# Router logits on four column groups with a folding product, and the last tile's transposes in halves

## The edit

The router weights are padded from 16 to 32 columns per feature slice, the upper 16 set to zero by GpSimd. They become the stationary operand, the transposed tile moves (128 columns), and slice k writes the column group k mod 4: four partial sums of 32 rows each in one PSUM bank. VectorE copies them to SBUF (`part_out`), and one more product with a 0/1 matrix (`fold`, made from the identity) adds the four groups and brings tokens back to the partitions (`folded`). In the last tile the first half of the transposes, with the third tile's logits ahead of it, goes between the first four and the last four slices of the last projection; the second half follows the projection, and VectorE instead of ScalarE copies it. The last tile's `h2` rows are written behind the softmax instead of ahead of it. Two PSUM banks change roles.

```diff
--- before.py
+++ after.py
@@ -1762,10 +1762,14 @@
             H = HT[:, 1024:2048].rearrange("p (j n) -> p j n", j=2)
             HTE = HT[:, 2048:3072].rearrange("p (c n) -> p c n", c=8)
             YP = HT[:, 3072:4096]
-            wr = wab_[:, 0:KD * NE].rearrange("p (k e) -> p k e", k=KD)
+            wr32 = wab_[:, :].rearrange("p (k e) -> p k e", k=KD)
+            wr = wr32[:, :, 0:NE]
+            part_lg = R[4][:, 0:512].rearrange("p (t n) -> p t n", t=NT)
+            fold = R[4][:, 512:512 + NE]
             lg, posm = sa, G
             lg3, aff3, posm3 = (ap.rearrange("p (t e) -> p t e", t=NT) for ap in (lg, aff, posm))
-            names = ("late", "n2", "wr", "rstd", "low", "t_done", "t_evac", "lg_done", "lgm", "exp", "aff", "affT", "wrn", "keep", "pos", "sel")
+            names = ("late", "n2", "wr", "rstd", "low", "t_done", "t_evac", "lg_done", "lgm", "exp", "aff", "affT", "wrn", "keep", "pos", "sel",
+                     "wrz", "pl_done", "pl_out", "fold", "high")
             E6 = {n: sem("r_" + n) for n in names}
             names = ("xg", "xc", "selw", "st", "stc", "used", "half", "silu", "h", "tp_done", "tp_evac", "y", "o_done", "o_free")
             E7 = {n: sem("e_" + n) for n in names}
@@ -1873,6 +1877,8 @@
             def _(pool):
                 g = G_()
                 sub = nc.gpsimd.tensor_tensor
+                pool.wait_ge(E4["o_done"], 2 * len(PAIRS))
+                g(nc.gpsimd.memset(wr32[:, :, NE:32], 0.0), E6["wrz"])
                 for i in (2, 3):
                     slot, (sm, val) = w5[i]
                     w = slab(slot)
@@ -1964,45 +1970,69 @@
                     if u >= 4:
                         pe.wait_ge(out5, u - 3)
                     for k in range(KD):
+                        if u == 2 * NT - 1 and k == KD // 2:
+                            logits(t - 1)
+                            pe.wait_ge(out5, u)
+                            turn_half(t, 0)
                         m = pe.matmul(PS[u % 4][:, :], mT[:, k, t * P:(t + 1) * P], slab(slot)[:, k, :],
                                       start=(k == 0), stop=(k == KD - 1))
                     m.then_inc(m5, 1)
 
+                def turn_half(t, hf):
+                    if t:
+                        pe.wait_ge((E6["low"], E6["t_evac"])[hf], t)
+                    else:
+                        pe.wait_ge(merge5, KD)
+                    for k in range(4):
+                        m = pe.transpose(PS[4 + hf][:, k * P:(k + 1) * P], x3[:, t, (4 * hf + k) * P:(4 * hf + k + 1) * P], ident)
+                    m.then_inc(E6["t_done"], 1)
+
                 def turn_x(t):
 
                     pe.wait_ge(out5, 2 * t + 2)
                     for hf in range(2):
-                        if t:
-                            pe.wait_ge((E6["low"], E6["t_evac"])[hf], t)
-                        else:
-                            pe.wait_ge(merge5, KD)
-                        for k in range(4):
-                            m = pe.transpose(PS[4 + hf][:, k * P:(k + 1) * P], x3[:, t, (4 * hf + k) * P:(4 * hf + k + 1) * P], ident)
-                        m.then_inc(E6["t_done"], 1)
+                        turn_half(t, hf)
 
                 def logits(t):
                     if t == 0:
                         pe.wait_ge(E6["wrn"], 1)
+                        pe.wait_ge(E6["wrz"], 1)
+                    else:
+                        pe.wait_ge(E6["pl_out"], t)
                     pe.wait_ge(E6["low"], t + 1)
-                    pe.wait_ge(E6["t_evac"], t + 1)
                     for k in range(KD):
-                        m = pe.matmul(PS[6][:, t * NE:(t + 1) * NE], hT[:, k, t * P:(t + 1) * P], wr[:, k, :],
-                                      start=(k == 0), stop=(k == KD - 1))
-                    m.then_inc(E6["lg_done"], 1)
+                        if k == 4 and t < NT - 1:
+                            pe.wait_ge(E6["t_evac"], t + 1)
+                        elif k == 4:
+                            pe.wait_ge(E6["high"], 1)
+                        g = 32 * (k % 4)
+                        m = pe.matmul(PS[6][g:g + 32, 0:P], wr32[:, k, :], hT[:, k, t * P:(t + 1) * P], start=(k < 4), stop=(k >= 4))
+                    m.then_inc(E6["pl_done"], 1)
+
+                def folded(t):
+                    if t == 0:
+                        pe.wait_ge(E6["fold"], 1)
+                    pe.wait_ge(E6["pl_out"], t + 1)
+                    pe.matmul(PS[7][:, t * NE:(t + 1) * NE], part_lg[:, t, :], fold, start=True, stop=True).then_inc(E6["lg_done"], 1)
 
                 for t in range(NT):
                     out_proj(2 * t)
                     if t:
                         turn_x(t - 1)
+                    if t >= 2:
+                        folded(t - 2)
                     out_proj(2 * t + 1)
-                    if t:
+                    if 1 <= t < NT - 1:
                         logits(t - 1)
-                turn_x(NT - 1)
+                folded(NT - 2)
+                pe.wait_ge(out5, 2 * NT)
+                turn_half(NT - 1, 1)
                 logits(NT - 1)
+                folded(NT - 1)
                 pe.wait_ge(*clean[0])
                 pe.wait_ge(E6["aff"], 1)
                 for t in range(NT):
-                    m = pe.transpose(PS[7][0:NE, t * P:(t + 1) * P], aff3[:, t, :], ident)
+                    m = pe.transpose(PS[6][0:NE, t * P:(t + 1) * P], aff3[:, t, :], ident)
                 m.then_inc(E6["affT"], 1)
                 pe.wait_ge(E6["late"], 1)
                 warm_up(pe, WARM_ROUTER, PS[0][:, 0:P])
@@ -2170,9 +2200,10 @@
                 for t in range(NT):
                     act.wait_ge(out5, 2 * t + 2)
                     a(nc.scalar.activation(junk2, x3[:, t, :], ACT.Square, accum_out=stat[:, t:t + 1]))
-                    act.wait_ge(E6["t_done"], 2 * t + 2)
-                    a(nc.scalar.activation(hT[:, 4:8, t * P:(t + 1) * P], PS[5][:, :].rearrange("p (k n) -> p k n", k=4), ACT.Copy),
-                      E6["t_evac"])
+                    if t < NT - 1:
+                        act.wait_ge(E6["t_done"], 2 * t + 2)
+                        a(nc.scalar.activation(hT[:, 4:8, t * P:(t + 1) * P], PS[5][:, :].rearrange("p (k n) -> p k n", k=4), ACT.Copy),
+                          E6["t_evac"])
                     rsqrt(a, stat[:, 8 + t:9 + t], stat[:, t:t + 1], 1.0 / D, E6["rstd"])
                 act.wait_ge(*clean[0])
                 act.wait_ge(E6["lgm"], 1)
@@ -2314,17 +2345,41 @@
                 dve.wait_ge(E6["n2"], 16)
                 dve.wait_ge(E6["wr"], 16)
                 v(tt(wr, wr, bc(norm2c, NE), ALU.mult), E6["wrn"])
-                for t in range(NT):
-                    for n in range(2):
-                        u = 2 * t + n
-                        xs = x3[:, t, n * 512:(n + 1) * 512]
-                        dve.wait_ge(m5, u + 1)
-                        v(tt(xs, xs, PS[u % 4][:, :], ALU.add), out5)
+                v(nc.vector.reduce_sum(fold, ident.rearrange("p (j e) -> p e j", j=4)[:, 0:NE, :], AX), E6["fold"])
+
+                def add_half(u):
+                    xs = x3[:, u // 2, u % 2 * 512:(u % 2 + 1) * 512]
+                    dve.wait_ge(m5, u + 1)
+                    v(tt(xs, xs, PS[u % 4][:, :], ALU.add), out5)
+
+                def low_half(t):
                     dve.wait_ge(E6["t_done"], 2 * t + 1)
                     v(nc.vector.tensor_copy(hT[:, 0:4, t * P:(t + 1) * P], PS[4][:, :].rearrange("p (k n) -> p k n", k=4)), E6["low"])
+
+                def part_out(t):
+                    dve.wait_ge(E6["pl_done"], t + 1)
+                    v(nc.vector.tensor_copy(part_lg[:, t, :], PS[6][:, 0:P]), E6["pl_out"])
+
+                def rows_normed(t):
                     dve.wait_ge(E6["rstd"], t + 1)
                     v(nc.vector.scalar_tensor_tensor(h2[:, t, :], x3[:, t, :], stat[:, 8 + t:9 + t], n2row, ALU.mult, ALU.mult))
-                lps = PS[6][:, 0:64].rearrange("p (t e) -> p t e", t=NT)
+
+                for t in range(NT - 1):
+                    add_half(2 * t)
+                    add_half(2 * t + 1)
+                    if t:
+                        part_out(t - 1)
+                    low_half(t)
+                    rows_normed(t)
+                add_half(2 * NT - 2)
+                part_out(NT - 2)
+                low_half(NT - 1)
+                add_half(2 * NT - 1)
+                dve.wait_ge(E6["t_done"], 2 * NT)
+                v(nc.vector.tensor_copy(hT[:, 4:8, (NT - 1) * P:NT * P], PS[5][:, :].rearrange("p (k n) -> p k n", k=4)), E6["high"])
+                part_out(NT - 1)
+                dve.wait_ge(E6["rstd"], NT)
+                lps = PS[7][:, 0:64].rearrange("p (t e) -> p t e", t=NT)
                 dve.wait_ge(*clean[0])
                 dve.wait_ge(E6["lg_done"], NT)
                 v(tt(lg3, lps, bc(stat[:, 8:12], NE), ALU.mult))
@@ -2334,10 +2389,11 @@
                 v(nc.vector.reduce_sum(stat[:, 4:8], lg3, AX))
```

(3 more changed lines are left out.)

## What the kernel has to compute

```python
x = x + jnp.einsum('bsd,de->bse', merged, w_out[l])
h2 = rmsnorm(x, norm2_w[l])
# in expert_choice_ffn(h2, ...): 16 experts, cap = 64
logits = jnp.einsum('bsd,de->bse', h, w_router).astype(jnp.float32)
aff = jax.nn.softmax(logits, axis=-1)
top_val, top_idx = lax.top_k(jnp.swapaxes(aff, 1, 2), cap)
xs = jax.vmap(lambda hb, ib: hb[ib])(h, top_idx)
```

## The kernel as it stood

| | |
|---|---|
| median of three runs | 2213.69 us (2211.64 to 2214.29) |
| profiled execution, span | 2210.6 us |
| TensorE products busy | 2058.2 us (93%) |
| VectorE, ScalarE, GpSimd busy | 909.4, 481.9, 230.5 us |
| mean granted TensorE clock | 0.994 of full speed |
| granted clock 885 to 902, 902 to 908, 908 to 916, 916 to 930, 930 to 945 us | 1.00, 0.88, 0.50, 0.61, 1.00 |
| busy share of the DMA engines, 970 to 1000 us | 1.00, at 428 GB/s |

### Profiler output for the unedited kernel

One profiled execution on the slowest core, in us unless ns is written; L12 is line 12 of the kernel. 1 busy time (PEld: TensorE's weight loads), 2 busy tenths in 40 slices (PEclk: granted clock), 3 DMA queues, 4 the chain that ended last, 5 costly groups with the idle time before them and its releaser, 6 DMA issues. The chain is left out here.

```text
span 2210.6 us, 25071 instructions
## 1 busy us (share of the span) xinstructions
PE 2058.2 (93%) x10178; PEld 1109.5 (50%) x10178; DVE 909.4 (41%) x1539; ACT 481.9 (22%) x879; POOL 230.5 (10%) x163
## 2 busy tenths in 40 slices
PE   8999999999999999799998898989898978999998
PEld 5885554445666785443433333333332325864444
DVE  2447767874566752401010100101010104796964
ACT  2445655412222500100000000000000002232333
POOL 1330000302333030000000000000000003221000
PEclk9999999999999999899999999999999999999999
DMA  7220111034222334399999999999999996211111
GB/s 263 77 84 34 39 39 28 19 94 119 77 78 77 116 115 200 149 400 427 427 428 428 428 428 427 428 428 426 429 427 428 428 428 251 101 58 59 61 58 38
DMA packets 112797, 499.98 MB, mean 226 GB/s; under 512 B 23529, under 2 KB 51207, under 8 KB 87467
## 3 DMA queue, kind: packets, MB, share of 16 engines
q1 hardware_dynamic: 112683, 498.39, 56.1%
HBM read 494.62 MB, written 5.06 MB: 226 GB/s over the span
## 5 line engine op out<-in xcount | busy, mean ns | idle before, releaser
L2054 PE MATMUL PS<-R 128*64 128x512 f32 x1024 | 230.4, 597 | 33.1 <-DMA R<-w_up 25.7
L2054 PE MATMUL PS<-SL,R 128*64 128x512 f32 x1024 | 227.9, 595 | 26.1 <-DMA SL<-w_gate 16.7
L2368 DVE TENSOR_TENSOR HT<-HT,PS 128x512 f32<-128x512 f32 x32 | 20.6, 684 | 369.6 <-PE PS L2054 369.6
L2054 PEld LDWEIGHTS PS<-SL,R 128*64 128x64 f32 x1024 | 72.3, 137 | 179.1 <-issue 127.0
L2054 PEld LDWEIGHTS PS<-R 128*64 128x64 f32 x1024 | 70.0, 137 | 182.1 <-issue 125.7
L2373 DVE COPY HT<-PS 64x512 f32<-64x512 f32 x16 | 10.9, 683 | 303.5 <-PE PS L2084 303.5
L2083 PE MATMUL PS<-SL,HT 128*64 128x512 f32 x256 | 114.4, 594 | 13.5 <-ACT HT L2198 6.2
L2083 PE MATMUL PS<-R,HT 128*64 128x512 f32 x256 | 114.3, 594 | 12.4 <-ACT HT L2198 7.0
L1240 PE MATMUL PS<-HT,X 128*128 128x512 f32 x256 | 116.7, 603 | 3.0 <-DVE R L1574 1.6
L2084 PE MATMUL PS<-SL,HT 128*64 128x512 f32 x256 | 114.9, 596 | 0.0
L2084 PE MATMUL PS<-R,HT 128*64 128x512 f32 x256 | 114.8, 595 | 0.0
(11 more groups left out here) (487 smaller groups left out, 3497.8 us busy)
## 6 DMA issues: line engine op xcount, KB each, us to landing
R<-w_gate SPq DMA_DIRECT2D x32, 2048.0 KB, 35.4
SL<-w_gate SPq DMA_DIRECT2D x32, 2048.0 KB, 33.6
SL<-w_up SPq DMA_DIRECT2D x32, 2048.0 KB, 32.8
R<-w_up SPq DMA_DIRECT2D x32, 2048.0 KB, 32.8
SL<-w_down SPq DMA_DIRECT2D x31, 2048.0 KB, 35.4
R<-w_down SPq DMA_DIRECT2D x28, 2048.0 KB, 28.8
SL<-w_in SPq DMA_DIRECT2D x18, 2048.0 KB, 7.7
SL<-grow SPq DMA_DIRECT2D x32, 256.0 KB, 4.6
```

Source lines behind the costliest of these rows:

```text
L2054: m = pe.matmul(banks[n][half * CAP:(half + 1) * CAP, :], XC[x // 2 % 2][:, 2 * j + k, toks], w[:, k, (2 * half + n) * 512:(2 * half + n + ...
L2368: tt(H[:, j, :], SG[j], UB[j][:, :], ALU.mult).then_inc(E7["h"], 1)
```

## Timing with the edit

The kernel needs nearly the same time, 0.27% more.

The kernel after takes 2217.73 us (median of 20 runs, 2215.19 to 2219.45), the one before 2211.64 us (median of 20 runs, 2209.13 to 2215.55): ratio 1.0027, 95% interval 1.0021 to 1.0033. It is slower by 6.1 us. The profiled execution after spans 2215.8 us, that of before 2210.6.

What follows compares the result with a forecast made beforehand. TensorE was to set the router's pace until the last output projection, then a serial chain, then expert weight streaming. About 1.6 us saved in the last tile, with all else netting zero, gave 2212.1 us, range 2209.6 to 2214.2.

Steps and rivals of the forecast that it cites:

- The sum of -1.6 us: Whole kernel: last tile saves about 1.6 us, earlier router changes net zero, moved normalisation nothing; forecast 2212.1 us.
- the overlap behind the router: Behind the router, expert weights stream with DMA engines busy until about 1820 us; gains reach the end one for one.
- the chain: Serial work from behind the last output projection to the first expert; its gain was to shorten the kernel equally.
- From the end of the last projection to the softmax: Last tile, to the first softmax operation: 4.2 us counted after against 5.87 before, saving about 1.6 us.
- the stretch of the projections: Router, earlier tiles: 1.9 us saved on two tiles' logits; folds 0.5, third tile's logits 0.9, half transposes 0.5; net zero.
- The last normalisation: Router's last tile: 1.285 us of work moves into VectorE's 1.26 us wait for the transposed affinities; effect nothing.
- The way to end slower that was named: Router logits: quarters do not overlap, each tile stays at 1.85 us; plus 1.8 us, 2215.5 us; slower at all 0.03.

## Afterwards

### Why the prediction was wrong

The forecast was 2212.1 us (2209.6 to 2214.2), with a chance of 0.91 for a change within 0.2% and 0.03 for slower; measured were 2217.73 us, above the range, and a ratio of 1.0027. The sum of -1.6 us was taken from 2213.69 us, a median of three runs; over 20 runs the kernel before takes 2211.64 us, so that the base stood 2 us too high and made the miss look smaller than it is: 7.7 us in the change itself.

- **The main cause of the slowdown** is not in the router. The change adds twelve VectorE instructions, and in the traces an instruction at position 64 + 128 n of that stream starts about 0.35 us late where it stands right behind a wait that has just ended. The twelve put such a position on an add of the second block, a thousand microseconds behind the router. With twelve useless memsets in the kernel before, and nothing of the change, the time rose by 7.0 us (ratio 1.0032, 1.0019 to 1.0044), where the whole change cost 6.1; with eight more memsets in the changed kernel the add started on time again and the time fell by 6.8 us, back to that of the kernel before (2210.9 us).
- **How 0.35 us become 8.** In the second block a scalar operation of VectorE (TENSOR_SCALAR) of 0.43 us had started 0.28 us ahead of a GpSimd sum of 2.36 us; now it starts 0.07 us behind one and waits it out (2.57 us). Two more meet the next sums, TensorE idles 5.13 us waiting for VectorE, the granted clock falls to 1.2 GHz for 6.8 us, and a group of products takes 6.61 us in place of 3.62. With GpSimd's last five sums made on 8 of 256 columns and the rest left out, the late start remained and the loss was gone (2209.7 us). The Trainium skill, "SBUF — State Buffer", section "Who interferes with whom", says that VectorE and GpSimd share a pair of ports that the first to issue holds for its whole instruction, and that `tensor_scalar` can need it; the trace agrees: 2.57 us where the sum came first, 0.43 us where the scalar operation did, and 0.69 us, no more than elsewhere, for an add with one operand in PSUM that started 0.24 us behind a sum.
- **The step that failed** is the overlap behind the router: "whatever the chain gains to reach the end one for one", with every later stage put at nothing. It was argued from the stage right behind the router, where the expert weights stream with the DMA engines busy. The experts passed on about 1.7 us of the 2.65 us gained: TensorE's group ahead of the trouble began 3.17 us earlier than before, 1.46 us of that from ahead of the change. But the stage behind the experts was not read. There three engines hand work to each other within tenths of a microsecond, and a kernel with other instruction counts does not run through it in the same way. That stage lost 8.33 us (88.17 in place of 79.84).
- **The terms of the sum were right in kind, and small.** From the end of the last projection to the softmax 4.2 us were forecast and 3.96 measured, against 5.87 before. For the stretch of the projections no net change was forecast; measured were 60.72 us in place of 61.13, as a tile's logits on four column groups took 0.64 us where 0.9 us was estimated, and 1.85 before. From the first projection to the first expert product the change saved 2.65 us, where 1.6 was forecast.
- **The last normalisation was placed rightly.** Moved behind the softmax, it was to vanish in VectorE's wait for the transposed affinities. From the first softmax operation to the first round of max the kernel took 3.26 us in place of 3.17.
- **The way to end slower that was named** (column groups that do not overlap, 2215.5 us) was not the one. At the pace of the projections (0.44 us for 512 columns) an instruction of 128 columns would take 0.11 us by estimate, and 64 of them 7 us one behind the other; they took 2.8 us.
- **What stays open.** With eight memsets more in the changed kernel, and so without this loss, the router's 2.65 us should show against the kernel before; the interval of the ratio, 0.9992 to 1.001, excludes all of it and neither shows nor rules out half. One sum still met a scalar operation there, and the stage took 1.08 us more than before, and the experts took 0.3 to 1.5 us more in the profiles with the new router than in those with the old (900.54 to 901.20 against 899.73 and 900.28); whether that is more than spread was not tried.

### What to carry to other kernels

A change of a few microseconds can alter the order in which engines meet in what follows, and its instruction count alone can do so; before its worth is summed up, the later stages must be looked at for places where two engines pass each other by tenths of a microsecond. Where VectorE's scalar operations run beside long GpSimd sums, as here 0.43 us beside 2.36 us, the order decides what the scalar operation takes. Fixing that order by a wait would be the remedy to try; no run here tried it. And to tell a change's own effect from such a shift, add as many useless instructions to the same engine in the kernel before, counting its waits too: here that reproduced the slowdown by itself.

### What the runs showed of the hardware

- VectorE starts an instruction late at some positions of its stream, all of the form 64 + 128 n (64, 192, 1600, 1728, 1984), where it stands right behind a wait instruction that has just ended: 0.29 to 0.47 us behind it, against 0.05 for the add elsewhere. At such a position behind a reciprocal of 3.35 us no delay shows, and none at 1472 after either, which had idled for 17.5 us but has no wait instruction right ahead (0.02 us behind its release). ScalarE does so too, at 832 in the traces of before and after (0.32 to 0.34 us). Near position 1600 the trace has an instruction load of 8 KB. That the loading of instructions is the cause is inferred from the spacing, as no run here can take it away; in the trace after, the load begins 0.67 us behind the late start, so it cannot be this transfer that was waited for. The Trainium skill, "Runtime: NRT & Kernel Launch", section "Instruction fetch mechanics", gives blocks of 16 KiB (256 instructions) and calls the crossing mostly hidden. The page of the profile has loads of that size in one queue and of 8 KB in the other; the load near position 1600 is 8 KB and the spacing 128, and where such a position follows a wait the delay is not hidden.
- Four column groups of 32 overlap: 16 instructions of 128 moving columns run in 0.64 us from the first start to the last end, where 0.11 us each, the estimate from 0.44 us for 512 columns, would make 1.8. With the 128-column stationary operand and 16 moving columns 16 instructions took 1.85.
